# Seven block products in place of eight for one more gate/up slot of a two-layer decoder trunk

## The diff under test

Gate/up slot 4 of each layer (slot 18 of the layer's 47) joins FAST. So its weights are stored as quarters, its weight sums are made, it takes 7 places of the ring in place of 4, and it runs through seven_products. All that is derived from FAST follows: places of the ring (QUAD0, BEFORE), the order in which slots are split (FREED_BY), and which two slots issue the two marking matmuls.

```diff
@@ -53,7 +53,7 @@
 SLOTS = DN0 + N_DN
 GU_HEAD = 4
 DN_TAIL = 4
-FAST = tuple(range(GU_HEAD + 1, FT))
+FAST = tuple(range(GU_HEAD, FT))
```

## The computation

```python
def reference(x, ...):
    for l in range(DEPTH):
        h = rms_norm(x, attn_pre_g[l])
        u = jnp.einsum('bsd,de->bse', h, w_in[l])
        ...
        y = jnp.concatenate([y_a, y_b, y_c, y_d], axis=-1)
        y = jnp.einsum('bse,ed->bsd', y, w_out[l])
        x = x + rms_norm(y, attn_post_g[l])
        h = rms_norm(x, ffn_pre_g[l])
        f = jax.nn.silu(jnp.einsum('bsd,df->bsf', h, w_gate[l])) * jnp.einsum('bsd,df->bsf', h, w_up[l])
        f = jnp.einsum('bsf,fd->bsd', f, w_down[l])
        x = x + rms_norm(f, ffn_post_g[l])
    return x
```

## Where the time went without the edit

| what | value |
|---|---|
| median of 3 runs | 1068.95 us (1065.86 to 1069.61) |
| profiled execution, its own time | 1068.87 us |
| its span | 1067.1 us |
| PE busy | 1044.1 us, 98% |
| DVE busy | 759.4 us, 71% |
| ACT busy | 498.6 us, 47% |
| chain that ended last | PE 92%, DVE 3%, ACT 2% |
| PE, gate/up slot 4 of a layer (48 matmuls of 512 columns) | 10.48 us |
| PE, a seven-product slot (84 matmuls of 256 columns) | 9.17 us |
| VectorE, one add of two weight quarters (L1389, L1392) | 0.69 us |

### Its profile

One profiled execution on the slowest core, in us unless ns is written; L12 is line 12 of the kernel. 1 busy time (PEld: TensorE's weight loads), 2 busy tenths in 40 slices (PEclk: granted clock), 3 DMA queues, 4 the chain that ended last, 5 costly groups with the idle time before them and its releaser, 6 DMA issues.

```text
span 1067.1 us, 19775 instructions
## 1 busy us (share of the span) xinstructions
PE 1044.1 (98%) x7894; PEld 776.7 (73%) x7894; DVE 759.4 (71%) x1571; ACT 498.6 (47%) x928; POOL 65.2 (6%) x86
## 2 busy tenths in 40 slices
PE   7999999999999999999999999999999999999997
PEld 5988895597888887444488888747878888864443
DVE  6999988987777877222679888898867777661014
ACT  5535454655555566212243464455646655551000
POOL 1000000011111100000000000001111111000000
PEclk9999999999999999999999999999999999999999
DMA  9522311365787966332032140227457887460001
GB/s 341 183 70 80 119 56 65 92 157 148 179 202 199 238 176 217 125 119 79 1 115 85 41 158 2 80 79 187 98 148 202 203 212 199 152 217 16 1 20 60
DMA packets 72876, 136.59 MB, mean 128 GB/s; under 512 B 8657, under 2 KB 8913, under 8 KB 72657
## 3 DMA queue, kind: packets, MB, share of 16 engines
q1 hardware_dynamic: 62992, 117.50, 33.5%
q0 software_dynamic: 9792, 17.83, 10.8%
HBM read 133.20 MB, written 2.10 MB: 127 GB/s over the span
## 4 chain that ended last, share of the span: by engine, by line
PE 92%; DVE 3%; ACT 2%; issue 1%; DMA 1%; SPq 0%; ACTq 0%; DVEq 0%
PE ps L589 56%; PE ps L696 28%; PE ps L593 3%; PE ps L855 1%; PE ps L839 1%; DVE ring L1413 1%; ACT ring L925 1%; DMA xs<-x_dram 1%; PE ps L774 1%; PE ps L759 0%; DVE E L1527 0%; ACT gbc L925 0%; PE ps L816 0%; PE ps L777 0%; DVE hT L1535 0%
## 5 line engine op out<-in xcount | busy, mean ns | idle before, releaser
L1413 DVE SCALAR_TENSOR_TENSOR ring<-raw,ring 128x512 f16<-128x512 f32 (+1 forms) x368 | 293.4, 834 | 142.7 <-ACT ring L925 142.7
L925 ACT ACTIVATE ring<-raw 128x512 f16<-128x512 f32 (+1 forms) x368 | 252.0, 741 | 139.9 <-PE ps L589 76.7
L589 PE MATMUL ps<-ring,U 128*128 128x512 f16 x1440 | 313.4, 379 | 0.0
L589 PEld LDWEIGHTS ps<-ring,U 128*128 128x128 f16 x1440 | 140.8, 98 | 166.7 <-issue 0.3
L589 PE MATMUL ps<-hT,ring 128*128 128x256 f16 (+1 forms) x1632 | 195.2, 279 | 0.0
L589 PEld LDWEIGHTS ps<-hT,ring 128*128 128x128 f16 x1632 | 159.3, 98 | 28.9
L696 PE MATMUL ps<-E,ring 128*128 128x256 f16 x1224 | 146.7, 274 | 5.7 <-ACT ps L925 5.7
L696 PE MATMUL ps<-hT,ring 128*128 128x256 f16 x1224 | 146.1, 273 | 0.0
L589 PE MATMUL ps<-ring,hT 128*128 128x256 f16 x1152 | 134.8, 275 | 0.7 <-DVE hT L1535 0.7
L696 PEld LDWEIGHTS ps<-E,ring 128*128 128x128 f16 x1224 | 118.2, 98 | 22.9 <-ACT ps L925 7.4
L696 PEld LDWEIGHTS ps<-hT,ring 128*128 128x128 f16 x1224 | 120.2, 98 | 14.4
(11 more groups left out here) (133 smaller groups left out, 829.8 us busy)
## 6 DMA issues: line engine op xcount, KB each, us to landing
raw<-weights_dram SPq DMA_DIRECT2D x402, 256.0 KB, 3.5
raw<-weights_dram POOLq DMA_DIRECT2D x68, 256.0 KB, 6.1
gbc<-gains_dram SPq DMA_DIRECT2D x8, 512.0 KB, 5.8
xs<-x_dram SPq DMA_DIRECT2D x4, 512.0 KB, 7.0
U<-weights_dram SPq DMA_DIRECT2D x8, 256.0 KB, 7.7
out_dram<-xs SPq DMA_DIRECT2D x8, 256.0 KB, 2.0
cst<-consts_dram SPq DMA_DIRECT2D x1, 1296.0 KB, 12.4
bd<-pool_w_dram SPq DMA_DIRECT2D x8, 16.0 KB, 9.5
```

Of the source, the lines that this page charges most:

```text
L589: ins = mm(dst, st, mv_, start=first and i == 0, stop=last and i == 2, **kw)
L925: return A(dst, src, ACT.Copy, scale=scale)
L1413: V.scalar_tensor_tensor(out=at[1], in0=src, scalar=W_SCALE, in1=at[0], op0=ALU.mult, op1=ALU.subtract).then_inc(lo_split, 1)
```

## Forecast, written ahead of the run

TensorE was taken to bound the kernel, with VectorE and ScalarE nearly as full. Terms -2.6 + 2.9 + 1.7 + 3.6 + 3.2 gave +8.8 on 1068.95, about 1077.8 us; predicted 1077.5, 8 in 10 between 1071.5 and 1081.5.

## On the chip

The kernel now needs 1.0% more time.

The changed kernel took 1079.43 us (median of four, 1078.36 to 1080.0) beside 1068.51 us of the kernel before (median of four, one run more than above): 10.9 us slower, ratio 1.0105, 95% interval 1.0084 to 1.0126. The prediction had 1077.5 us in 1071.5 to 1081.5. The profiled execution took 1078.95 us, its span is 1077.1 us, against 1067.1 before.

The account below looks back on a forecast made before the run.

Parts of the forecast that it names:

- TensorE saves, two layers: Fifth gate/up slot, both layers: seven block products in place of eight save TensorE 2.6 us in all.
- tile 3's activations late, layer 0: Layer 0's head: activations come 2.9 us later, TensorE has 1.2 us in hand, so it loses 1.7 us.
- tile 3's activations late, layer 1: Layer 1's head: TensorE already waits for these activations, so their 2.9 us delay counts in full.
- first copy at slot 4, layer 0: Fifth gate/up slot: ScalarE's first-product copy ends near 256.5, wanted at 254.7, costing about 1.8 us.
- first copy at slot 4, layer 1: Fifth gate/up slot: the same late ScalarE copy of the first product was to cost about 1.8 us here too.
- last slots of layer 0 free together: Last fast and first down slot come free together; TensorE waits 3.6 us in place of about 0.4: +3.2 us.
- The saving on TensorE: Fifth gate/up slot: 10.48 us as eight block products, 9.17 as seven, so 1.31 us saved per layer.
- Tile 3's activations: Slot 18's low parts precede tile 3's norms; VectorE takes 5.3 us, not 2.5: +1.7 and +2.9 us.
- The copy at slot 4: Fifth gate/up slot: ScalarE, held by slot 21's split and the hidden units, copies late: +3.6 us, both layers.
- The ring: Layer 0's last fast and first down slots: ring places shift by one, adding 3.2 us of TensorE waiting.

## Afterwards

### Why the prediction was right, and where its sum was short

The prediction said 1077.5 us, slower, and 1079.4 was measured beside 1068.5 before. The main cause of the outcome: the seven-product form of one more slot saves TensorE 2.4 us in all, but it puts new waits on TensorE, 9.8 us in all, and in the profile 3.3 us of half clock stand behind them. Two kinds of wait come from preparing the slot on VectorE and ScalarE where TensorE has no slack: one for the activations of tile 3, the last of the four tiles of 128 tokens (both layers), and one for ScalarE's copy of the slot's first product out of PSUM (layer 0). The third comes from the ring's places at the end of layer 0's gate/up. With most of VectorE's extra work left out (and so part of this slot's weights), two pieces of ScalarE's list put in another order and the ring's shift undone, the same seven products ran at 1066.9 us beside 1068.4, 1.5 us faster; with the change as it is, the kernel is 10.9 us slower.

Point by point, foreseen against measured (us; the waits are the idle time of TensorE in the trace after, less that of before):

| term | foreseen | measured |
|---|---|---|
| TensorE saves, two layers | -2.6 | -2.4 (9.17 in place of 10.36 us a slot) |
| tile 3's activations late, layer 0 | +1.7 | +1.85 (1.52 and 0.33) |
| tile 3's activations late, layer 1 | +2.9 | +2.88 (3.48 less 0.60) |
| first copy at slot 4, layer 0 | +1.8 | +1.84 |
| first copy at slot 4, layer 1 | +1.8 | 0 |
| last slots of layer 0 free together | +3.2 | +3.19 (3.61 less 0.42) |
| half clock behind long waits | not foreseen | +1.66 (head, layer 1), +1.62 (end of gate/up, layer 0) |
| overlap of matmuls lost at the three new gaps of layer 0's head | not foreseen | +0.5 (0.16 each) |

The measured terms come to 11.2 us. The spans of the two profiles differ by 10.0, as the profile before lost 1.2 us more in the kernel's first 40 us, where it shows a lower granted clock (0.89 against 1.00 from 10 to 26 us) that came and went among variants of the changed kernel too. The clock terms are read from equal work at full clock: from tile 3's transposes to slot 4 TensorE took 27.81 us in layer 1 after the change and 26.15 with the long wait gone; from the long wait of layer 0 to the next it took 20.55 us, and 18.93 in a run in which the clock stayed full. At the end of layer 1's gate/up, where the long wait was there already, this stretch took 20.59 us both before and after.

- The saving on TensorE was right in kind: it is what is left when the waits are gone. Its size was read 0.1 us a slot too large. The slot as eight products took 10.36 us (48 matmuls that start 0.216 us apart, 252.27 to 262.63), not 10.48.
- Tile 3's activations: the 2.9 us of added VectorE work ahead of them were foreseen, and the waits came out within 0.15 us. In layer 1 VectorE was busy on this slot 5.28 us in place of 2.41, without a pause, and the wait grew by the same 2.9. With VectorE's work on the slot cut, the waits fell by 1.2 us only, from 1.52 to 0.34 and from 3.48 to 2.29: VectorE then waited for ScalarE's last copy and for its square of the tile, which stood behind that copy, and was held 4.10 us. With the square ahead it was held 3.19 us, and the waits were 0 and 1.37 us; the 0.77 us that stayed in layer 1 are the 0.78 by which 3.19 exceeds 2.41. In the changed kernel itself the square ended 0.17 us before VectorE was done, so its place cost nothing there (the square ahead without the cut was not run).
- The copy at slot 4: right in layer 0 in place, size and cause. Moving ScalarE's copies ahead of slot 21's split removed the 1.84 us, and the kernel came to 1077.0 us. In layer 1 the term was wrong: the wait was 0. TensorE had come 1.66 us later to slot 4 because of the slow clock behind its wait of 3.48 us, so the copy was in time. With the long wait shortened the clock stayed full, and a wait of 1.01 us came there.
- The ring: right. The kernel before with one place skipped, and so with only that effect, was 5.0 us slower: 3.2 us of waiting and 1.4 us of slow clock behind it account for 4.6.
- The step that failed is the price of a wait. The prediction counted the wait's own length. Behind the waits of 3.48 and 3.61 us the granted clock was 0.57 and 0.50 over some 2.7 us, 1.2 GHz in place of 2.4 for most of that time, and 3.3 us were lost in all. The kernel before showed this already: in its layer 1 the twelve matmuls behind its 3.61 us wait took 2.46 us, not 1.48.
- That the time fell inside the range is partly luck: the 1.8 us that did not come in layer 1 offset more than half of the 3.3 us of slow clock that was left out.

The Trainium skill, in "TensorE: Matmul & The Clock Gate", section "What's actually happening", describes the half rate of 1.2 GHz as the default state of the array, from which activity releases it. By it a long wait can cost more than its own length, and this trace agrees: 0.50 granted from 390.5 to 393.3 us, full behind the wait of 1.84 us.

The rival that the wait is only a matter of order was tried in one way and failed: with slot 19's split put behind the norm of tile 3 the transposes came on time, but TensorE waited 3.39 and 4.34 us for the low halves, and the kernel took 1082.4 us, 14.5 over before. Other orders were not tried.

### What to carry to other kernels

When a form of the work saves the busiest engine a little, count what it asks of the engines that prepare its operands, at the place in their fixed order where it falls, and follow the chain until the busy engine takes the result: here 1.2 us saved per layer stood against 2.9 us more on VectorE ahead of a norm. Look at what a change in size shifts in ring allocation, since a pair of slots that come free together cost 5 us by itself. A wait of some microseconds on TensorE has to be priced with the slow matmuls that may stand behind it, which the trace of the kernel before shows where it already has such a wait.

### What the runs showed of the hardware

- The time lost to the clock behind a wait varies between profiles of nearly the same code. Behind the 3.61 us wait at the end of layer 0's gate/up TensorE needed 18.93 us to the next wait in three kernels (389.53 to 408.46 in the one with the copies moved), 20.32 and 20.55 in two, and 21.63 in the one with the later split (391.95 to 413.58): 0, 1.4, 1.6 and 2.7 us lost. The Trainium skill, in "TensorE: Matmul & The Clock Gate", section "What's actually happening", says that the count of slow matmuls at the start of a kernel changes from run to run of that same kernel; these profiles, each of another kernel and in mid-kernel, are in line with that. One profile of such a stretch does not tell two kernels apart by less than that.
- A wait of 2.29 us was followed by the slow clock (granted 0.69 in the 3.5 us behind it), while waits of 1.84, 1.52 and 1.37 us were followed by full speed, and so were three of the six waits of 3.61 us above.
- A wait costs a little more than its idle time. In the kernel before, batches of twelve matmuls last 1.47 us each but start 1.31 us apart (395.97 and 397.28), so one overlaps the next by 0.16. The two batches around a wait of 0.42 us start 1.89 us apart (392.76 and 394.65): 0.58 us for 0.42.

```profile
392.76 1.47 PE L696 MATMUL ps<-E,ring 128*128 128x256 f16 x12
394.65 1.48 PE L696 MATMUL ps<-E,ring 128*128 128x256 f16 x12 [0.42 <-ACT ps L925]
395.97 1.47 PE L696 MATMUL ps<-hT,ring 128*128 128x256 f16 x12
397.28 1.47 PE L696 MATMUL ps<-E,ring 128*128 128x256 f16 x12
```
